# Recurrent scan of a hybrid encoder: where the old state is added, and in which order the steps are issued

**Profile.** The page is one execution under the profiler, slowest core; times in us unless marked ns, Lnnn a source line. Parts: engine busy times, 40 slices in busy tenths (PEclk is TensorE's granted clock), DMA queues, the critical chain, the costliest instruction groups (busy, mean ns, idle before and its releaser), DMA issues. The chain is left out here.

```text
span 3440.5 us, 94366 instructions
## 1 busy us (share of the span) xinstructions
PE 3195.9 (93%) x41220; PEld 2326.3 (68%) x41220; DVE 2062.6 (60%) x4053; ACT 1140.3 (33%) x2840; POOL 0.2 (0%) x4
## 2 busy tenths in 40 slices
PE   5999999999998999999969999577999999999988
PEld 5567887788777656666655555344577778887765
DVE  3455565556654357777771699734566666676542
ACT  4024444344433243333321201113144444444430
POOL 0000000000000000000000000000000000000000
PEclk7999999999999999999989999688999999999999
DMA  5121112112112301101102111021100000000003
GB/s 217 37 70 59 60 60 71 53 52 66 65 45 83 123 31 37 50 31 37 37 19 103 53 47 51 19 86 49 45 23 22 21 17 17 17 23 23 27 27 110
DMA packets 65540, 179.02 MB, mean 52 GB/s; under 512 B 9072, under 2 KB 22256, under 8 KB 65136
## 3 DMA queue, kind: packets, MB, share of 16 engines
q1 hardware_dynamic: 53328, 143.95, 12.7%
q10 hardware_dynamic: 11808, 29.07, 2.3%
HBM read 157.27 MB, written 15.73 MB: 50 GB/s over the span
## 5 line engine op out<-in xcount | busy, mean ns | idle before, releaser
L1015 PE MATMUL bank<-BY,W 128*128 128x384 f32 x1024 | 345.7, 497 | 39.4 <-DVEq L1838 27.1
L881 PE MATMUL bank<-BH,W 128*128 128x384 f32 x1024 | 343.3, 490 | 3.2 <-ACT HX L1319 2.6
L1678 DVE SCALAR_TENSOR_TENSOR RBF<-bank,ID 128x256 bf16<-128x256 f32 x480 | 189.3, 421 | 220.9 <-PE bank L634 214.2
L1015 PEld LDWEIGHTS bank<-BY,W 128*128 128x128 f32 x1024 | 196.8, 194 | 173.9 <-DVEq L1838 28.2
L881 PEld LDWEIGHTS bank<-BH,W 128*128 128x128 f32 x1024 | 191.9, 192 | 134.0 <-issue 13.8
L1115 PE MATMUL bank<-BH,W 128*128 128x384 f32 x768 | 250.4, 487 | 0.3 <-ACT BH L1467 0.3
L1015 PE MATMUL bank<-BZ,W 128*128 128x384 f32 x640 | 213.2, 497 | 17.7 <-DVE BZ L2098 17.7
L1818 DVE SCALAR_TENSOR_TENSOR CACC<-CU,CV,CACC 128x798 f32<-128x798 f32 x232 | 224.2, 1042 | 0.0
L1115 PEld LDWEIGHTS bank<-BH,W 128*128 128x128 f32 x768 | 145.5, 190 | 104.6 <-ACT BH L1467 3.5
L601 PE MATMUL bank<-BH,W 128*128 128x384 f32 x512 | 195.3, 513 | 1.2 <-ACTq L1488 1.2
L1015 PEld LDWEIGHTS bank<-BZ,W 128*128 128x128 f32 x640 | 124.4, 195 | 106.5 <-issue 18.2
(11 more groups left out here) (296 smaller groups left out, 6170.6 us busy)
## 6 DMA issues: line engine op xcount, KB each, us to landing
W<-in_mod_w SPq DMA_DIRECT2D x80, 512.0 KB, 3.5
W<-in_rw_w_in SPq DMA_DIRECT2D x68, 512.0 KB, 3.4
W<-in_hy_w_in SPq DMA_DIRECT2D x32, 512.0 KB, 4.2
x_scratch<-BX ACTq DMA_DIRECT2D x32, 384.0 KB, 4.3
W<-in_cf_w_in SPq DMA_DIRECT2D x24, 512.0 KB, 3.4
W<-in_rw_w_out SPq DMA_DIRECT2D x16, 512.0 KB, 4.1
W<-in_hy_w_out SPq DMA_DIRECT2D x8, 512.0 KB, 3.8
W<-in_cf_w_out SPq DMA_DIRECT2D x8, 512.0 KB, 3.9
```

What stands on the lines that cost most here:

```text
L881: mm = pe.matmul(pj(h), W[:, s, k, :], BH[:, k, tok(h)], start=(k == 0), stop=(k == KT - 1))
L1015: mm = pe.matmul(pj(h), lhs(k), rhs(k, h), start=(k == 0), stop=(k == nk - 1))
L1678: v.scalar_tensor_tensor(RBF[:, d, :, :], xout(d), -1.0, bc(ID2[:, 1 if r < NBF else 0, :], GC), ALU.mult, ALU.add).then_inc(ir_ready, 1)
```

**Starting point.**

| What | Before |
|---|---|
| Median of 3 runs | 3444.77 us (3443.33 to 3445.63) |
| The profiled execution's own time, and its span | 3442.28 us, 3440.5 us |
| TensorE busy (PE), share of the span | 3195.9 us, 93% |
| VectorE busy (DVE) | 2062.6 us, 60% |
| ScalarE busy (ACT) | 1140.3 us, 33% |
| Mean busy share of the DMA engines, rate | 52 GB/s over the span |
| Granted TensorE clock, mean | 0.963 of full speed |

**Reference program.**

```python
def rwkv7_mixer(h, ...):                      # 16 heads of N = 64, two directions
    ...
    def step(S, inp):
        r_t, w_t, k_t, v_t, a_t, b_t = inp
        sa = jnp.einsum('dbhij,dbhj->dbhi', S, a_t)
        S = S * w_t[..., None, :] + sa[..., None] * b_t[..., None, :] + v_t[..., None] * k_t[..., None, :]
        return S, jnp.einsum('dbhij,dbhj->dbhi', S, r_t)
    _, ys = lax.scan(step, S0, xs)
    ...
    return (y.astype(h.dtype) * jax.nn.silu(g)) @ w_out

def trunk(x, c, ...):
    for i in range(DEPTH):
        mod = jax.nn.silu(c) @ mod_w[i] + mod_b[i]
        shift, scale, gate = jnp.split(mod[:, None, :], 3, axis=-1)
        hn = rmsnorm(x, norm_g[i]) * (1 + scale) + shift
        o = mixer(i)(hn)                      # rwkv7, hyena, conformer, rwkv7
        x = x + gate * o
    return rmsnorm(x, final_g)
```

**Patch.** The state update: the identity product in `p` is left out. After the `rhs` copy ScalarE scales the old state into a new tile STG, and VectorE computes ST = gs * PSUM + STG in one operation for each direction, for the chunks with an old state. ScalarE keeps the update of the chunks without one.

The orders: all three lists are new. `KS` and `bt` become one step for each direction (`KS0`, `KS1`, `bt0`, `bt1`), with a semaphore for each. In groups 0 and 2, `bt` now precedes `KS` in the bank of its direction.

The output products: of the first product after an RWKV or Hyena layer, k = 0 to 6 of both halves are issued earlier, in the last window of the scan (steps `o0` to `o7`, in the places of the absent `k0+` to `k7+`) or in the last Hyena tile.

Elsewhere: ScalarE signals each PSUM bank of the Hyena spectra by itself, HSR and HDR lie in another part of BX, and the last projection of a Hyena tile is split in two around the first spectrum. The vectors of a pair come by a DMA for each pair. Several semaphores are merged.

```diff
 PE: state update
             if name[0] == "p":
                 if u == 0:
-                    pe.wait_ge(bt_read, q * 2 + 2)
+                    for d in range(2):
+                        pe.wait_ge(bt_read[d], q + 1)
                 pe.wait_ge(sa_ready, w)
                 for d, c in chunks(u):
                     o = slice((4 + d) * CH, (5 + d) * CH)
                     for rows in H2:
                         pe.matmul(SQB[rows, o], BT[rows, p, d, c, 1, :], VT[rows, SGS[s][d] * GC + c, :], start=True, stop=False)
-                    if state:
-                        for rows in H2:
-                            pe.matmul(SQB[rows, o], ID2[rows, 0, :], ST[rows, u % 2, d, :], start=False, stop=False)
                     for rows in H2:
                         mm = pe.matmul(SQB[rows, o], BT[rows, p, d, c, 0, :], SA[rows, u % 2, d, :], start=False, stop=True)
                 mm.then_inc(p_full, 1)
 ACT: after the rhs copy
+                if (u or s == 1) and (u < GC - 1 or s == 0):
+                    act.wait_ge(ex_ready, q + (2 if u == GC - 1 else 1))
+                    act.wait_ge(st_ready, J * 10 + P_STEPS[s] + u)
+                    for d in range(2):
+                        gs = GSC[:, s, d, u:u + 1] if u < GC - 1 else GSC[:, 1, d, GC:GC + 1]
+                        ins = act.activation(STG[:, d, :], ST[:, u % 2, d, :], ACT.Identity, scale=gs)
+                    ins.then_inc(stg_ready, 1)
 DVE: new step
+        def dve_state(v, J, s, name):
+            u = int(name[1])
+            v.wait_ge(stg_ready, J * 8 + (S_STEPS[s] + u + 1 - (s != 1)))
+            v.wait_ge(ex_ready, J * NSG + s + (2 if u == GC - 1 else 1))
+            v.wait_ge(p_full, J * 10 + (P_STEPS[s] + u + 1))
+            for d in range(2):
+                gs = GSC[:, s, d, u:u + 1] if u < GC - 1 else GSC[:, 1, d, GC:GC + 1]
+                ins = v.scalar_tensor_tensor(ST[:, 1 - u % 2, d, :], SQB[:, (4 + d) * CH:(5 + d) * CH], gs, STG[:, d, :], ALU.mult, ALU.add)
+            ins.then_inc(st_ready, 1)
...
 PE: first output product
+        def pe_early_out(pe, l, h, ks):
+            for k in ks:
+                pe.matmul(pj(h), W[:, 0, k, :], BY[:, k, tok(h)], start=(k == 0), stop=False)
...
+                if name[0] == "o" and name[1].isdigit():
+                    h, k = int(name[1]) // 4, int(name[1]) % 4 * 2
+                    if name == "o0":
+                        weights((l, "out"), 0, 0)
+                        pe.wait_ge(y_ready, NRM[l] * KT + KT - 1)
+                    if k == 0:
+                        pe.wait_ge(mask_ready[h], J * NSG)
+                    pe_early_out(pe, l, h, range(k, min(k + 2, KT - 1)))
...
 PE: Hyena spectra
-                project(j + 1, 2, (1,))
+                project(j + 1, 2, (1,), 0, 6)
+                at_(hy_dve, HDV, j, "sums")
+                spectrum(((5, 0, 0, 0, HFS), ... (7, 1, 3, 1, HFS))).then_inc(hy_pe, 1)
+                project(j + 1, 2, (1,), 6, KT)
                 at_(hy_dve, HDV, j, "sides")
-                spectrum(((5, 0, 0, 0, HFS), ... (7, 1, 3, 1, HFS))).then_inc(hy_pe, 1)
+                at_(hy_act, HAC, j, "eSa")
+                spectrum(((5, 0, 0, 1, HFD), (5, 1, 1, 1, HFD)))
+                at_(hy_act, HAC, j, "eSb")
+                spectrum(((6, 0, 2, 1, HFD), (6, 1, 3, 1, HFD)))
                 at_(hy_act, HAC, j, "eS")
-                spectrum(((5, 0, 0, 1, HFD), ... (7, 1, 3, 0, HFD))).then_inc(hy_pe, 1)
+                spectrum(((7, 0, 1, 0, HFD), (7, 1, 3, 0, HFD))).then_inc(hy_pe, 1)
...
```

The DVE list, first third, shows how the new state steps (`p1.0`, `p2.0`, `p3.0`) stand among the others:

```diff
 DVE_ORDER
-    "mask1.1", "mask0.1", "L4.1", "x0.1", "LNf.1", "decay0.2", "x1.1", "decay1.2", "decay2.2", "x2.1", "decay3.2", "u2.1", "rate0.2",
+    "L4.1", "decay0.2", "decay1.2", "x0.1", "mask1.1", "mask2.1", "decay2.2", "p1.0", "x1.1", "decay3.2", "LNf.1", "rate0.2", "p2.0", "x2.1",
+    "mask0.1", "u2.1", "rate1.2", "x3.1", "u3.1", "packA1.2", "packRb.2", "p3.0", "x4.1", "packA0.2", "modR.1", "y3.0", "u4.1", "L.2", "L4.2",
```

More of the change, by code:

```diff
@@ L205, in trunk_program @@
         ST, SA = own("ST", [P, 2, 2, CH]), own("SA", [P, 2, 2, CH])
-        RHS = own("RHS", [P, 2, CH])
+        RHS, STG = own("RHS", [P, 2, CH]), own("STG", [P, 2, CH])
         alone.close()
@@ L242, in trunk_program @@
         HF = bx[:, 0:3072].rearrange("p (n x) -> p n x", n=6)
-        HSR, HDR = (bx[:, o:o + 1536].rearrange("p (n x) -> p n x", n=3) for o in (3072, 4608))
+        HSR, HDR = (bx[:, o:o + 1536].rearrange("p (n x) -> p n x", n=3) for o in (0, 1536))
         HA = bx[:, 3072:6144].rearrange("p (n x) -> p n x", n=6)
@@ L257, in trunk_program @@
         pj_free = [sem(f"pj_free{h}") for h in range(2)]
-        sc_ready, ce_ready = sem("sc_ready"), sem("ce_ready")
-        mod_part, mod_copy, mod_sel, mod_free, gs_ready = (sem(n) for n in ("mod_part", "mod_copy", "mod_sel", "mod_free", "gs_ready"))
+        c_dve, ce_ready = sem("c_dve"), sem("ce_ready")
+        mod_part, mod_copy, mod_sel, mod_free = (sem(n) for n in ("mod_part", "mod_copy", "mod_sel", "mod_free"))
         sq_ready, sq_used = sem("sq_ready"), sem("sq_used")
@@ L294, in trunk_program @@
         abm_full = sem("abm_full")
-        ks_score, bs_score = sem("ks_score"), sem("bs_score")
+        ks_score, bs_score = [sem(f"ks_score{d}") for d in range(2)], sem("bs_score")
         mask_ready = [sem(f"mask_ready{i}") for i in range(3)]
@@ L300, in trunk_program @@
         vt_read = sem("vt_read")
-        bt_full = sem("bt_full")
-        bt_read = sem("bt_read")
+        bt_full, bt_read = ([sem(f"bt_{n}{d}") for d in range(2)] for n in ("full", "read"))
+        stg_ready, vrw_ready = sem("stg_ready"), sem("vrw_ready")
         l_ready = sem("l_ready")
@@ L373, in with_mods, with steps @@
             return l == layers[0]
-        def steps(order, J, J0, mods):
+        def steps(order, J, J0, mods, out=False):
             for entry in order:
@@ L381, in steps @@
                     yield name, N, int(s) if s else None
+                elif out and N == J0 + KT and name[0] == "k" and name[1].isdigit():
+                    yield "o" + name[1], N, None
         def scanned(q):
@@ L411, in ch4 @@
             return ap.rearrange("p d (c t) -> p d c t", c=GC)
-        P_STEPS = (0, 4, 7)
+        P_STEPS, S_STEPS = (0, 4, 7), (0, 3, 6)
         def bc(ap, n, at=1):
             return ap.unsqueeze(at).to_broadcast([ap.shape[0]] + list(ap.shape[1:at]) + [n] + list(ap.shape[at:]))
-        cfv_ready, cf_tanh, cu_zero, cf_conv, ln_sq = (sem(n) for n in ("cfv_ready", "cf_tanh", "cu_zero", "cf_conv", "ln_sq"))
-        ln_mean, ln_c, ln_t, ln_r, ln_rt, ln_dg, ln_full, ln_j = (sem(n) for n in ("ln_mean", "ln_c", "ln_t", "ln_r", "ln_rt", "ln_dg", "ln_full", "ln_j"))
-        hym_ready, hyc_ready, hyd_ready, hyp_ready, hyw_ready = (sem(n) for n in ("hym_ready", "hyc_ready", "hyd_ready", "hyp_ready", "hyw_ready"))
+        cfv_ready, cf_tanh, cf_dve, cf_pe, ln_sq = (sem(n) for n in ("cfv_ready", "cf_tanh", "cf_dve", "cf_pe", "ln_sq"))
+        ln_t, ln_r, ln_rt, ln_j = (sem(n) for n in ("ln_t", "ln_r", "ln_rt", "ln_j"))
+        hym_ready, hyc_ready, hyd_ready, hyp_ready = (sem(n) for n in ("hym_ready", "hyc_ready", "hyd_ready", "hyp_ready"))
         has_ready = sem("has_ready")
         mlp_full, mlp_arg, mlp_sin = sem("mlp_full"), sem("mlp_arg"), sem("mlp_sin")
-        hy_pe, hy_dve, hy_act, hy_u, hy_g = sem("hy_pe"), sem("hy_dve"), sem("hy_act"), sem("hy_u"), sem("hy_g")
+        hy_pe, hy_dve, hy_act, hy_g = sem("hy_pe"), sem("hy_dve"), sem("hy_act"), sem("hy_g")
         HPE = ("t0", "hi0", "fw0", "Fa", "inv0", "t1", "hi1", "fw1", "Fb", "inv1", "S", "D", "L")
-        HDV = ("decay", "u0", "z0", "Fa", "v", "u1", "Fb", "sides", "y", "rn")
-        HAC = ("t0", "hi0", "win", "i0", "t1", "hi1", "i1", "abs", "eS", "eD", "eL")
+        HDV = ("decay", "u0", "z0", "Fa", "v", "u1", "Fb", "sums", "sides", "y", "rn")
+        HAC = ("t0", "hi0", "win", "i0", "t1", "hi1", "i1", "abs", "eSa", "eSb", "eS", "eDa", "eDb", "eD", "eL")
         def at(eng, sem_, names, j, name):
@@ L479, in load, with tiles @@
                 sp.dma_start(W[:, s, :, :], src).then_inc(w_ready[s], 16)
-            def tiles(key, rounds, source, done=None, between=None):
+            def tiles(key, rounds, source, done=None, between=None, have=0):
                 base = plan[key][1]
@@ L485, in tiles @@
                 user = (lambda i, s: (w_used[s], i + done)) if done is not None else (lambda i, s: (pj_full[1], i * 4 + (base + s - 3)))
-                for s in range(slots):
+                for s in range(have, slots):
                     load(s, source(0, s), free[s])
@@ L518, in decay_weights, with vectors @@
                                              a[name][inst, d][:, bass.ds(j * P, P)]).then_inc(w2_ready, 16)
+                    def vectors(j):
+                        if J0 + j:
+                            sp.wait_ge(vec_ready, J0 + j)
```

(117 more changed lines are left out.)

59 lines of the change are left out of this document (32 added, 27 removed), and 40 rows, old and new, of tables (ACT_ORDER, DVE_ORDER, PE_ORDER).

**Effect.** Run time went down by 0.8%.

| What | Before | After |
|---|---|---|
| Median | 3444.5 us (4 runs, 3443.33 to 3445.63) | 3416.4 us (4 runs, 3411.65 to 3423.72) |
| Ratio to before, 95% interval | 1 | 0.992 (0.9901 to 0.9939) |
| The profiled execution's own time, and its span | 3442.28, 3440.5 us | 3423.72, 3421.9 us |
| TensorE busy | 3195.9 us | 3170.6 us |
| VectorE busy | 2062.6 us | 2110.8 us |

The kernel became 28 us faster, 0.8%. Its runs spread over 12 us, and the profiled one is the slowest of the four.

What follows compares the result with a forecast made beforehand. The prediction took TensorE to bound the scan. Gains of 31 + 15 + 13 = 59 us, less 9 for new waits, gave 3395 us, range 3360 to 3425, with faster held at 0.88.

Steps and rivals of the forecast that it cites:

- the identity products: In the `p` steps of two RWKV layers: leaving them out frees 128 x 0.24 = 31 us of TensorE time.
- Hyena's spectra: In Hyena: a signal per bank starts TensorE after the first copy, saving 15 of 27.3 us of waits.
- the early products: At the scan's end: output products fill waits for BY's last rows, 7.6 and 4.8 us, and idle time; 13 us gained.
- new waits: 9 us taken off the gains, as VectorE works in order and now stands in the recurrence.
- TensorE bounds the scan: In the second scan TensorE is busy 661 of 680 us, VectorE 437 and ScalarE 296.
- almost in full: In the scan: TensorE work taken out should come off the end nearly whole.
- the hop from `p` to the next `rhs`: In the recurrence: it stays about as long, with VectorE's pair of operations taking 0.52 us like ScalarE's.
- way to the other side: State step delays the inverse or waits in VectorE's queue: 0.7 us for 128 steps, 90 us, 3476 us; slower at 0.08.

**Why it became faster, and by less than forecast.**

The forecast was 3395 us, 50 below before: 31 for the identity products, 15 for Hyena's spectra, 13 for the early products, less 9 for new waits. The kernel measured 3416.4, 28 below.

**That TensorE bounds the scan was right for the changed kernel.** The step said that TensorE bounds the scan, so that work taken out of it comes off the end almost in full. With the identity products put back into the changed kernel as dead work, and nothing else changed, it took 3451.8 us: 35 us more by medians, 30 between the two profiles, for products whose time was forecast at 31 from the distance of their starts.

**The term for new waits was mis-sized: this is the step that failed.** The forecast took off 9 us for it. The terms that could be measured one at a time in the changed kernel are 35 (products put back), 11 (old spectra put back) and at most 9 (early products taken out), so 46 to 55 together by medians; 28 arrived. So some 18 to 27 us came back as waits and worse order, two to three times the forecast. Single medians carry some 5 us each, so this is uncertain by about 10. That the time still lies within the forecast range, 9 us from its end, is owed to the width of the range and not to this term.

**Where they came from.** With the state update alone, in the old lists, the kernel took 3428.4 us, 16 below before, of products worth 30 to 35. So the larger part of the loss comes with the state update, which this run has together with the small parts of the change only (signals for each direction, the DMA for each pair, merged semaphores). The traces of this run and of the kernel before have the same steps on TensorE, so they can be compared start by start: of 29.7 us that go at the `p` steps of the two scans, 12.2 are left at the ends, and five places in the windows give back 18.3. About half of that is time that the identity products had filled: a product of the inverse directly behind a `p` step waits for RBF (VectorE's operation between two products of the inverse) or for a ScalarE copy, this result comes as soon after its own source as before, and TensorE now stands idle where it had worked on the products (6.4 us in two places, and most of 4.2 us in a third). The other half is VectorE's list: the state step `p1.0` waits behind an operation of 0.69 us, so the new state is done 1.50 us after the products where it was 0.87 (3.9 us), and a small copy that `ab.2` needs stands behind the state step `p3.0` (3.8 us).

The prediction's words for this were that work taken out comes off the end "almost in full", and that the hop from `p` to the next `rhs` stays about as long. The first does not hold where another engine's result, not TensorE, ends last. The second holds for the operation itself, 0.48 us where ScalarE's took 0.52, and for most steps (0.85 us from the last products to the new state, as before), but not for those that VectorE reaches late, behind other operations of its list: one of eight in each window with the old lists (1.50 us), and two with the new lists (1.87 and 2.12 us). The forecast's way to the other side, a state step that holds up VectorE's queue or waits in it, at 0.7 us for each of 128 steps, is thus real, but small: all that was lost in the scans is about 0.14 us for each step (17.5 us by 128), and the queue is about half of it.

**The new lists gave no gain that the runs show.** With the old lists in the changed kernel it took 3409.4 us, 7 below, with overlapping intervals. In the trace of the changed kernel `BS` waits 12.5 us in 16 windows for VectorE, since it was put directly behind `lora`, and waits that nothing releases are 22 us; with the old lists the first is gone and the second is 4 us. That the times differ by less says that the new lists save elsewhere; where, no run shows.

**Hyena was mis-sized by a little.** 15 us were forecast, from 27.3 us of waits; putting the old signals back cost 11 us, and 7.3 us of that lie between the first and the last tile's row of BY (492.1 against 484.8). The forecast said that TensorE starts after the first copy. Behind `S`, ScalarE first copies the projection whose end was moved there, and TensorE's wait stayed at 1.8 us; behind `D` it fell from 1.7 to 0.7. A part of the gain was not in the forecast: the wait for VectorE's sums ahead of `S`, which got a signal of its own, fell from 5.0 to 1.8 us.

**The early products did not fill the waits that were named.** The forecast took 13 us for them, since they would fill the waits for the last rows of BY, 7.6 and 4.8 us. Both waits are there after the change with the same length. The early products run in the last window ahead of the chain that ends in BY, so they lengthen the window about as much as they shorten what follows: without them the second scan was 5.5 us shorter and the tail 5.9 us longer, and in the first layer the scan was 10.0 us shorter and the output stage 2.0 us longer. By medians they are worth 9 us, and the runs do not separate that from nothing.

**The main cause of the measured outcome:** 30 to 35 us of TensorE work and about 11 us of Hyena waits went, and the early products gave at most 9. Some 18 to 27 us came back, most of it with the state update: the products had filled the time of other engines' results in some places, and in others the state step's place in VectorE's in-order list makes TensorE wait.

**What to carry to other kernels.**

Work taken from a busy engine comes off the end only where nothing else ends last. Ask at each place what the engine takes next and when that is ready: here only 12 of 30 us were left with the old lists, though TensorE was listed as 97% busy. And where the change hands a step to an engine that works in order, price each place where the new step waits, and what stands behind it in the list, not only its duration. A finer signal helps only if the engine that sends it reaches it earlier; look at what stands ahead of it in that engine's list. Filling a wait takes work that may be issued inside the wait; work issued ahead of the chain that ends the wait only moves.

**What the runs showed of the hardware.**

Waits without a releaser are not noise here. In the changed kernel TensorE stands idle 22 us in 44 places that the profile puts down to "issue"; in the other runs with the new lists it is 17 to 24 us; with the old lists it is 4 and 5 us, with and without early products, and 8 before the change. Of the 44 places 37 lie inside a run of products of one kind, nearly all of them 64x64, and 38 ended 1.2 to 1.7 us after a 16 KB packet of the instruction queue had landed, while those packets landed about 6.5 us apart in the scans, so that chance would give three or four. With the products' time put back it is 43 of 45. That points to instructions that arrive late where many small products follow each other; no run changed it by itself, so it stays a reading. The small DMA of a pair's vectors is not the cause: the kernels with old orders have it too.

TensorE's busy time hides short waits. With the state update alone, in the old orders, TensorE was busy 18 us less in the two scans (from 1702.6 to 1684.8, the sum of the windows), where putting the products back into the changed kernel raised it by 32. The Trainium skill, Perfetto Trace Analysis, section Tensor Engine Instruction (MATMUL, LD_WEIGHTS), says that the end of a TensorE instruction is estimated from its size and not observed. The trace agrees as far as it goes: a 64x64 product is listed with 218 ns while the next group of four starts about 0.12 us later, so a pause of a tenth of a us between two products doesn't show as idle. The distance between starts is the better measure: by it the state update alone left 12.2 us of 29.7, and gave back 18.3 in five places, while the idle time of TensorE in the scans grew by only 6.6 us in the profile (from 46.7 to 53.3, the windows less the busy time).
